# Attention query tile packed two heads to 128 partitions, and weight splits moved within the queues

**Trace summary.** One profiled execution on the slowest core, in us unless ns is written; L12 is line 12 of the kernel. 1 busy time (PEld: TensorE's weight loads), 2 busy tenths in 40 slices (PEclk: granted clock), 3 DMA queues, 4 the chain that ended last, 5 costly groups with the idle time before them and its releaser, 6 DMA issues.

```text
span 1639.8 us, 24356 instructions
## 1 busy us (share of the span) xinstructions
PE 1587.3 (97%) x10613; PEld 1450.2 (88%) x10613; DVE 1001.7 (61%) x1303; ACT 704.0 (43%) x794; POOL 18.6 (1%) x77
## 2 busy tenths in 40 slices
PE   6999999999999999999999999999999997899997
PEld 6889998798899989999898999989999886799997
DVE  6775556768765566454777635485445766764546
ACT  4725344557253444343363434334334354343432
POOL 1000000000000000000000000000000000000000
PEclk9999999999999999999999999999999999999999
DMA  8346554553555646555553755556555632365551
GB/s 264 122 153 207 180 189 171 206 167 113 172 191 185 199 156 218 190 183 181 179 182 102 256 180 182 187 176 201 185 192 177 207 125 70 110 220 190 181 182 50
DMA packets 198457, 286.21 MB, mean 175 GB/s; under 512 B 9287, under 2 KB 167055, under 8 KB 198351
## 3 DMA queue, kind: packets, MB, share of 16 engines
q1 hardware_dynamic: 194943, 272.20, 50.6%
q0 software_dynamic: 3264, 11.93, 2.3%
q10 hardware_dynamic: 144, 0.52, 0.1%
HBM read 283.58 MB, written 1.05 MB: 174 GB/s over the span
## 4 chain that ended last, share of the span: by engine, by line
PE 78%; DVE 14%; ACT 5%; issue 1%; DMA 1%; SPq 0%; DVEq 0%; ACTq 0%
PE ps L382 74%; DVE wlo L293 4%; ACT whi L288 3%; PE ps L415 2%; DVE x L495 1%; DVE res L492 1%; DVE arena L2008 1%; DVE xt L454 1%; DVE stats L469 1%; DMA raw<-in_mla_w_dq 1%; ACT arena L828 1%; DVE small L794 1%; DVE res L466 1%; DMA raw<-in_w_in_mlstm 1%; DVE nt L484 1%
## 5 line engine op out<-in xcount | busy, mean ns | idle before, releaser
L382 PE MATMUL ps<-xt,whi 128*128 128x256 f32 x4016 | 728.7, 284 | 0.0
L293 DVE TENSOR_TENSOR wlo<-raw,whi 128x2048 fp32r<-128x2048 f32 (+2 forms) x262 | 583.0, 2254 | 114.7 <-ACT whi L288 114.6
L382 PEld LDWEIGHTS ps<-xt,whi 128*128 128x128 f32 x4016 | 630.5, 192 | 8.4 <-issue 4.0
L382 PE MATMUL ps<-xt,wlo 128*128 128x256 f32 x2008 | 568.4, 283 | 0.0
L288 ACT ACTIVATE whi<-raw 128x2048 fp32r<-128x2048 f32 (+2 forms) x262 | 483.4, 1878 | 20.2 <-DMA raw<-in_w_out 5.1
L382 PE MATMUL ps<-whi,yt 128*128 128x512 f32 (+1 forms) x1472 | 463.9, 388 | 6.2 <-DVE wlo L293 5.1
L382 PEld LDWEIGHTS ps<-xt,wlo 128*128 128x128 f32 x2008 | 385.5, 192 | 0.0
L382 PEld LDWEIGHTS ps<-whi,yt 128*128 128x128 f32 x1472 | 275.9, 189 | 63.3 <-DVE wlo L293 7.6
L382 PE MATMUL ps<-wlo,yt 128*128 128x512 f32 (+1 forms) x736 | 284.6, 387 | 0.0
L691 DVE SCALAR_TENSOR_TENSOR arena<-arena,ps 128x512 f32<-128x512 f32 x76 | 52.1, 686 | 374.6 <-issue 284.8
L382 PE MATMUL ps<-whi,xt 128*128 128x256 f32 (+4 forms) x988 | 231.5, 323 | 7.6 <-DVE yt L1513 3.7
(11 more groups left out here) (220 smaller groups left out, 706.6 us busy)
## 6 DMA issues: line engine op xcount, KB each, us to landing
raw<-in_ffn_w_up SPq DMA_DIRECT2D x76, 1024.0 KB, 5.4
raw<-in_ffn_w_down SPq DMA_DIRECT2D x76, 1024.0 KB, 4.9
raw<-in_ffn_w_gate SPq DMA_DIRECT2D x44, 1024.0 KB, 5.3
raw<-in_diff_w_qkv SPq DMA_DIRECT2D x12, 1024.0 KB, 5.1
raw<-in_w_in_conv SPq DMA_DIRECT2D x10, 1024.0 KB, 5.7
raw<-in_w_out SPq DMA_DIRECT2D x8, 1024.0 KB, 5.0
raw<-in_w_in_mlstm SPq DMA_DIRECT2D x7, 1024.0 KB, 8.2
raw<-in_w_in_mlstm SPq DMA_DIRECT2D x8, 768.0 KB, 4.2
```

The source lines that it names most:

```text
L293: nc.vector.tensor_tensor(wlo[:, u.slot, 0:u.size], raw[:, u.slot, 0:u.size], whi[:, u.slot, 0:u.size].bitcast(F32), ALU.subtract).then_in ...
L382: m = nc.tensor.matmul(out_, p, q, start=first and n == 0, stop=last and n == 2, skip_group_check=True)
```

**Starting point.**

| what | value |
|---|---|
| time, median of 3 (lowest, highest) | 1641.7 us (1640.2, 1643.11) |
| profiled execution | 1641.7 us, span 1639.8 us, mean granted clock 0.992 |
| TensorE busy | 1587.3 us, 97% of the span |
| VectorE busy | 1001.7 us, 61% |
| ScalarE busy | 704.0 us, 43% |
| GpSimd busy | 18.6 us, 1% |
| ScalarE `whi<-raw` L288, 262 times | 483.4 us, mean 1878 ns |
| VectorE `wlo<-raw,whi` L293, 262 times | 583.0 us, mean 2254 ns |
| chain that ended last | TensorE 78%, VectorE 14%, ScalarE 5% |

**Computes.**

```python
def _mla(x, positions, w_dq, q_norm, w_uq, w_dkv, kv_norm, w_ukv, w_o):
    cq = _rmsnorm(x @ w_dq, q_norm)
    q = (cq @ w_uq).reshape(b, s, h, MLA_NOPE + MLA_ROPE)          # 128 + 64
    q = jnp.concatenate([q[..., :MLA_NOPE], _rope(q[..., MLA_NOPE:], ...)], axis=-1)
    ckv = x @ w_dkv
    c_kv = _rmsnorm(ckv[..., :MLA_KV_LORA], kv_norm)
    k_pe = _rope(ckv[..., None, MLA_KV_LORA:], positions, MLA_ROPE_THETA)
    kv = (c_kv @ w_ukv).reshape(b, s, h, MLA_NOPE + MLA_V)
    k = jnp.concatenate([kv[..., :MLA_NOPE], jnp.broadcast_to(k_pe, ...)], axis=-1)
    v = kv[..., MLA_NOPE:]
    # causal softmax of q k^T * 192 ** -0.5, times v
    return o.reshape(b, s, h * MLA_V) @ w_o
# then: residual and layer norm, a squared-relu MLP, a differential-attention
# layer, another MLP, and the second block (SwiGLU, convolution and mLSTM mixers)
```

**Modification.** The rotary queries get a tile of their own in the arena, with heads 2i and 2i+1 in the two halves of the partitions of one column block: `mla_qp` is 4 by 256 and not 8 by 256. The rotary score matmuls contract over the 64 rows of their head. ScalarE copies the turned queries with two 128-partition copies and not four 64-partition ones, and GpSimd's zeroing of `kvm` is gone, with its semaphore. The splits are issued at other places. On ScalarE unit 11 moves from before to after the key copies, unit 12 from before the loop into step 4, and unit 13 from after the loop into step 6; 14 stays behind the loop. On VectorE unit 8 moves ahead of the rotary rotation, 9 and 10 stay behind it, 11 moves from before the loop into step 3, 12 from step 8 into step 5, and 13 from after the loop into step 7; 14 stays behind the loop.

```diff
--- before.py
+++ after.py
@@ -854,7 +854,7 @@
         A = Arena()
         mla_qn = A.take(H1, S)
         mla_kn = A.take(H1, S)
-        mla_qp = kvm.rearrange("p l k s -> p (l k s)").rearrange("p (h s) -> p h s", s=S)
+        mla_qp = A.take(H1 // 2, S)
         mla_kp = A.take(S)
         mla_v = A.take(TT, H1 * VD)
         mla_att = Attention("mla", H1, 1, True, (NOPE + ROPE) ** -0.5, A, ((2, 3), (6, 7), (4, 5)))
@@ -868,7 +868,6 @@
         m_hi = sem("m_hi")
         m_lo = sem("m_lo")
         m_qpe = sem("m_qpe")
-        q_zero = sem("q_zero")
         m_qpt = sem("m_qpt")
         m_copied = sem("m_copied")
         m_v0 = sem("m_v0")
@@ -963,15 +962,13 @@
             pe.wait_ge(m_copied, 10)
 
             def score(h, banks):
-
                 bank, = banks
-                if h == 1:
-                    pe.wait_ge(m_copied, 12)
+                r = slice(ROPE * (h % 2), ROPE * (h % 2) + ROPE)
                 for q, ks, lo, hi in ((0, 0, 0, P), (1, 1, P, 2 * P), (1, 0, 2 * P, 3 * P)):
                     qs, kk = slice(q * P, q * P + P), slice(ks * P, ks * P + P)
                     nc.tensor.matmul(bank[:, lo:hi], mla_qn[:, h, qs], mla_kn[:, h, kk],
                                      start=True, stop=False, skip_group_check=True)
-                    m = nc.tensor.matmul(bank[:, lo:hi], mla_qp[:, h, qs], mla_kp[:, kk],
+                    m = nc.tensor.matmul(bank[:, lo:hi], mla_qp[r, h // 2, qs], mla_kp[r, kk],
                                          start=False, stop=True, skip_group_check=True)
                 return m
 
@@ -1042,21 +1039,18 @@
                     nc.scalar.activation(dst[:, 2 * j:2 * j + 2].rearrange("p a b -> p (a b)"),
                                          ps[:, bank + j, :], ACT.Copy).then_inc(m_copied, 1)
                 if u is not kn:
-                    split.after(u, 5 if u is qn1 else AHEAD)
+                    split.after(u)
                 if u is qn1:
                     nc.scalar.activation(exp_ready[:, :], ones[0:1, 0:1], ACT.Exp)
             act.wait_ge(m_qpt, 1)
-            act.wait_ge(q_zero, 1)
             for j in range(2):
-                for k in range(2):
-                    r = slice(ROPE * k, ROPE * k + ROPE)
-                    nc.scalar.activation(
-                        mla_qp.rearrange("p (i k) s -> p i k s", k=2)[r, 2 * j:2 * j + 2, k, :],
-                        ps[r, 6 + j, :].rearrange("p (i s) -> p i s", s=S),
-                        ACT.Copy).then_inc(m_copied, 1)
-            split.after(kn, 5)
+                nc.scalar.activation(mla_qp[:, 2 * j:2 * j + 2].rearrange("p a b -> p (a b)"),
+                                     ps[:, 6 + j, :], ACT.Copy).then_inc(m_copied, 1)
+            split.after(kn)
             for i in range(H1 + 3):
                 mla_att.scalar_step(act, i, lambda h, o_: y_hi(act, m_yhi, h, o_[:, 0:S]))
+                if i in (4, 6):
+                    split.after(v, 2 + i // 2)
             split.after(v, 6)
 
         def rotate(link, src, dst, tables, heads, half, tmp):
@@ -1115,6 +1109,7 @@
             lows(range(QC, LC - 1), (QC + 2, QC + 2))
             wait_done(dve, qp)
             dve.wait_ge(m_turned, 4)
+            split.after(qp)
             for t in range(TT):
                 src = ps[:, t, :].rearrange("p (h e) -> p h e", e=ROPE)
                 dst = qpe[:, t, :].rearrange("p (h e) -> p h e", e=ROPE)
@@ -1122,8 +1117,7 @@
                 rotate(link, src, dst, (rope_m[:, t, 0], rope_m[:, t, 1]), H1, ROPE // 2,
                        tmp).then_inc(m_qpe, 1)
                 dve.wait_ge(m_qpe, t + 1)
-            split.after(qn1, 5)
-
+            split.after(qn1)
             def value_copy(t, n):
                 if (t, n) == (1, 1):
                     wait_done(dve, v)
@@ -1139,8 +1133,8 @@
                     dve, m_yhi, h + 1, m_ylo, h, mla_att.o_bank(h)[:, 0:S]))
                 if i < 2:
                     value_copy(1, i)
-                if i == H1:
-                    split.after(v)
+                if i in (3, 5, 7):
+                    split.after(v, 3 + (i - 3) // 2)
             split.after(v, 6)
 
 
@@ -2194,7 +2188,6 @@
             nc.gpsimd.memset(mtril[:, :], 0.0)
             nc.gpsimd.memset(sel[:, :, :], 0.0)
             nc.gpsimd.memset(ones[:, :], 1.0)
-            nc.gpsimd.memset(kvm[:, :, :, :], 0.0).then_inc(q_zero, 1)
             for k, f in enumerate(freqs(10000.0, ROPE) + freqs(500000.0, ROT)):
                 m = nc.gpsimd.memset(rope_f[:, k:k + 1], float(f))
             m.then_inc(consts, 1)
```

**After the run.** The edit cost 0.54% of the run time.

| | before | after |
|---|---|---|
| time, median (lowest, highest) | 1641.7 us (1640.2, 1643.11) | 1649.42 us (1648.44, 1651.66) |
| ratio, 95% interval | | 1.0054 (1.0042 to 1.0065) |
| profiled execution: time, span | 1641.7, 1639.8 us | 1652.01, 1650.1 us |
| TensorE busy | 1587.3 us | 1600.6 us |
| VectorE busy | 1001.7 us | 1002.0 us |

The changed kernel is slower by 7.7 us between the medians and 8.9 us by the ratio; the medians of the table are of five executions each, and the median of all sixteen of the changed kernel is 1650.5 us. VectorE has the same work. TensorE is busy 13.3 us longer with the same 10,613 matmuls.

The account below looks back on a forecast made before the run. TensorE, busy 97% of the span, sets the end, but a VectorE-ScalarE circle bounds the attention loop. Terms +4.5, +0.3, +0.4, -0.4 and +0.3 sum to +5.1 us: 1646.8 us, range 1643.2 to 1650.5.

Parts of the forecast that it names:

- two VectorE splits: Steps 3 and 5 of the attention loop: each 2.25 us split lengthens the circle by its whole length, +4.5 us.
- closed circle of the attention loop: VectorE and ScalarE waiting for each other in the attention loop, claimed to set 3.26 us per head.
- the 64-row matmuls were put at zero: Attention scores: the smaller matmuls lie beside the circle or before the first weights land, so they bring nothing.
- the third: VectorE split in step 7: mostly hides behind TensorE's `w_o` piece of 2.12 us from 85.50, +0.3 us.
- the moves out of the place behind the loop: Splits leaving the place behind the loop bring nothing, since TensorE runs 17.72 us without a wait from 90.64.
- The ScalarE splits: Two splits in the attention loop, 1.88 us each in gaps of 1.69 us: +0.4 us.
- The earlier key copies: One ScalarE split fewer ahead lets them start up to 0.8 us sooner; TensorE uses about 0.4: -0.4 us.
- The clock: At 0.50 from 84 us after a thin stretch; may fall earlier in the longer loop, +0.3 us.
- Two ScalarE copies fewer and 1.8 us less of zeroing: Copies and zeroing lie beside the circle or before the first weights land, so they bring nothing.

**Why the prediction was wrong.**

Two causes of about the same size make the kernel slower. One is the changes between 128-row and 64-row matmuls in the attention scores, which alone cost 3.8 us. The other is two VectorE splits placed in the closed circle of the attention loop: with all the split places moved and nothing else, the kernel took 4.7 us more, of which these two are 4.4. The prediction had the second and left out the first.

The forecast was a slower kernel, 1646.8 us, within 1643.2 to 1650.5 us. The way was right, and the median, 1649.42 us, lies in the range, but the ratio, 1.0054, puts the loss at 8.9 us where 5.1 us was forecast, at 1650.6 us a little past the range's upper end.

**The step that failed: the 64-row matmuls were put at zero.** The prediction took the score matmuls, like the copies, as work beside the circle that sets the loop, at no cost: masking and maxima on VectorE, exponentials and result half on ScalarE, and the next masking, each waiting for the one before, 3.26 us per head. The 64-row matmuls of one head, all in one half of the partitions, are as long as 128-row ones (with the scores grouped by row count six of them took 0.86 us with one change ahead, and six of the others 0.67 us), but they stand between 128-row ones, and each change of the row count costs TensorE 0.20 us: a head's scores and the change behind them take 1.17 us more (six changes), 0.79 us with four changes and 0.39 us with two. With the new tile and 64-row matmuls alone, and all splits where they had been, the kernel took 1645.58 us against 1641.75 us, ratio 1.0024, 3.8 us more. With the same tile and split places and 128-row matmuls it took 1641.38 us against 1641.55 us. With both kinds kept but grouped, so that two changes were left of six, 1643.34 us against 1641.75 us. So the changes of row count are this half of the loss. The page "TensorEngine Tiling (Array Packing)" of the Trainium skill says, under "Tiling Modes", "Mode switching requires drain: Changing tiling mode (not just tile) drains the TensorE". By that page, the pairs of 64-row matmuls in different halves would not pay, and only the change of mode would; the traces agree, with 0.20 us for a change and none between the halves, as the next rows show.

The profile before held the number. Differential attention, later in the same kernel, puts 64-row score matmuls (L1302), in alternating halves of the partitions, between 128-row products of split weights (L382). TensorE's timeline of the kernel before:

```profile
358.01 0.94 PE L1302 MATMUL ps<-arena 64*128 64x128 f32 x12
358.88 0.39 PE L382 MATMUL ps<-whi,xt 128*128 128x256 f32 x1
...
359.22 0.39 PE L382 MATMUL ps<-whi,xt 128*128 128x256 f32 x2
359.45 0.28 PE L382 MATMUL ps<-wlo,xt 128*128 128x256 f32 x1
...
361.72 0.28 PE L382 MATMUL ps<-whi,xt 128*128 128x256 f32 x1
361.93 0.38 PE L1302 MATMUL ps<-arena 64*128 64x128 f32 x2
```

Two L382 take 0.23 us from start to start (359.22 to 359.45), 0.12 us each, but from an L382 to an L1302 it is 0.21 us (361.72 to 361.93); and twelve L1302, which go from half to half, take only 0.87 us together with the change behind them. A change of row count has a price there, a change of half has not. More than that: without 0.20 us for the change it is 0.056 us for each of the twelve, half of the 0.11 us of a 64-row matmul behind one in the same half. In the trace they start two at a time, 0.11 us from one two to the next, so neighbours in different halves run side by side. The changed kernel has none of this, since all of a head's rotary matmuls lie in one half.

**Why 1.17 us per head beside the circle came onto the path.** The 3.26 us circle bounds the loop only from head 3 on. Before that TensorE is the bound: the chain that ended last stays on it, over value products and scores, from 57.88 to 66.26 us, and VectorE waits for it. The first three heads' scores lie in that stretch, and the fourth's right behind it; these made head 3 late by 3.6 us in the changed kernel, and by 4.1 us with the new tile and 64-row matmuls alone. From there, with these alone, TensorE's work per head exceeds the circle by a little, 3.44 against 3.26 us. The prediction took the bound of the steady loop for that of its start.

**The splits: right, but for small terms.** The reasoning was that a VectorE split between the result half and the next masking lengthens the circle by its whole length, that the third hides behind the output product, and that the moves out of the place behind the loop bring nothing. With the split places alone changed the kernel took 1646.43 us against 1641.75 us, ratio 1.0027. Steps with a VectorE split lasted 2.20 us longer, twice, which is 4.4 of its 4.7 us. The small terms were off by little. The ScalarE splits were put at +0.4 us for two and cost nothing in the loop: the exponentials behind them began 1.32 us after the masking, and 1.31 us in the kernel before. The earlier key copies were put at -0.4 us, and in the changed kernel it was 6.85 us from ScalarE's second pair of query copies to TensorE's turning of the rotary queries (49.68 to 56.53) and not 7.21 (49.58 to 56.79), -0.36 us.

**The clock: a right direction, a wrong size in the profiled execution.** It was put at +0.3 us for an earlier fall. In the profiled execution TensorE was at 1.2 GHz from about 80 to 97 us and not from about 84 to 87. There a change of row count costs 0.29 us (a pair takes 0.72 us against 0.43 us for one without a change), and the last head's masking waited 2.25 us for its scores. With the moved splits alone, the time from the last masking to the long stretch of the output product went from 9.45 to 9.98 us (81.19 to 90.64, and 85.65 to 95.63), +0.5 us. The third VectorE split, put at +0.3 us, lies there too, so these +0.5 us answer to 0.6 us of the forecast, and no run separates the two. The two halves measured apart, 4.7 and 3.8 us, add up to 8.5 us, between the 7.7 and the 8.9 us of the whole; in the traces the output product's long stretch begins 5.0 and 3.35 us late, 8.3 us together, and 10.4 us late with the whole change. So an extra loss from their meeting in the clock is seen in that one trace, but not shown in the times.

**What was rightly put at zero.** Two ScalarE copies fewer and 1.8 us less of zeroing brought nothing. TensorE began its first transposes at 6.83 us and not 8.58, and then stood still 4.76 us and not 3.04 for the first split weights.

**What to carry to other kernels.**

Cutting zero rows out of a matmul saved nothing here, where the moving columns stayed the same and the neighbours lay in the same half of the partitions, and it costs where the row count changes between neighbours: count the changes and price them from a place in the trace where both kinds already meet. Keep one row count (zeros on one side are enough), or group the matmuls by row count, in alternating halves of the partitions where that can be had (not tried here for these scores), with no second sum opened in a bank before the first is closed, as it was in the grouped kernels here, which no longer compute the reference. Before work is called hidden behind a loop's steady bound, look at the loop's first steps, where another engine may be the bound; and before work is moved into an idle gap of an engine that takes part in a closed circle, compare its length with the gap: a split of 1.9 us fitted into ScalarE's 1.69 us gap at no cost (its row overlaps those of its neighbours by about 0.1 us at each end), while 2.28 us placed directly ahead of the instruction that feeds the circle cost 2.20.

**What the runs showed of the hardware.**

- Changing between 128-row and 64-row matmuls cost 0.20 us each time at 2.4 GHz, in either direction (0.79 us for four, 0.39 us for two), and 0.29 us at 1.2 GHz. A change between the two halves of the partitions with 64 rows in each had no such price: twelve matmuls in alternating halves took 0.87 us with one change, about 0.056 us each, where matmuls of 64 rows in one half took 0.11 us each, so two in different halves ran side by side.
- The stretch at 1.2 GHz at the end of the loop, about 84 to 87 us in the kernel before, did not come in every trace. With the slower matmuls alone the clock stayed at 2.4 GHz there, and from the last masking to the long stretch of the output product it took 8.0 us (85.98 to 93.99) and not 9.45, which gave back 1.4 of the 4.8 us by which the last head was late. With zero-padded 128-row matmuls on the packed tile it stayed up too, with TensorE busy 5.40 of the 8 us ahead and not 5.33, and it took 8.0 us as well (81.43 to 89.42). What held it up is not shown.
